# Gate columns of the modulation moved from TensorE to VectorE, with keys, values and heads interleaved

**Profiler page.** How to read it: one execution, slowest core, us unless ns; L and a number is a source line. 1 busy time by engine, 2 the same in 40 slices (tenths; PEclk the granted TensorE clock), 3 DMA queues, 4 the chain that set the end, 5 groups by cost and what they waited for, 6 DMA issues and landing times.

```text
span 843.4 us, 13180 instructions; the slowest of 8 cores (837.7 to 843.4 us)
## 1 busy us (share of the span) xinstructions
PE 812.0 (96%) x5054; PEld 732.1 (87%) x5054; DVE 407.1 (48%) x686; ACT 276.4 (33%) x403; POOL 76.0 (9%) x77
## 2 busy tenths in 40 slices
PE   3799999999999999999999999999999999999995
PEld 1499999999998888888888888888999999988994
DVE  2556979967352214212422232322533557578663
ACT  1256767676341103111310130111334332235240
POOL 1025534300000000000000000000100000000011
PEclk9689999999999999999999999999999999999997
DMA  8989867546560003100310030002395433346741
GB/s 246 333 257 293 239 223 223 176 143 207 159 194 3 1 1 100 51 1 1 101 50 1 1 98 28 1 0 75 106 316 170 181 127 94 111 170 222 201 134 53
DMA packets 30445, 107.32 MB, mean 127 GB/s; under 512 B 3612, under 2 KB 3868, under 8 KB 29616
## 3 DMA queue, kind: packets, MB, share of 16 engines
q1 hardware_dynamic: 27072, 91.70, 35.8%
q0 software_dynamic: 3312, 14.78, 4.9%
HBM read 97.15 MB, written 9.32 MB: 126 GB/s over the span
## 4 chain that ended last, share of the span: by engine, by line
PE 88%; DMA 4%; DVE 3%; issue 2%; SPq 1%; ACT 1%; POOLq 0%; DVEq 0%; ACTq 0%; POOL 0%
PE blk L882 37%; PE blk L921 28%; PE blk L898 8%; PE side L997 5%; DMA mod_b<-w_mod 2%; PE side L970 2%; DMA wlo_raw<-w_units 2%; PE side L1037 1%; PE blk L854 1%; SPq L479 1%; PE side L1035 1%; ACT whi L661 1%; PE side L1016 1%; DVE wlo L1219 1%; PE side L1057 1%
## 5 line engine op out<-in xcount | busy, mean ns | idle before, releaser
L882 PE MATMUL blk<-whi,hrem 128*128 128x512 f32 x896 | 283.2, 393 | 0.0
L882 PEld LDWEIGHTS blk<-whi,hrem 128*128 128x128 f32 x896 | 168.4, 188 | 36.2
L1219 DVE TENSOR_TENSOR wlo<-wlo_raw,whi 128x1024 fp32r<-128x1024 f32 x119 | 150.9, 1289 | 86.8 <-ACT whi L661 84.9
L882 PE MATMUL blk<-wlo,hrem 128*128 128x512 f32 x448 | 174.9, 390 | 0.0
L921 PE MATMUL blk<-hown,whi 128*128 128x272 f32 (+1 forms) x848 | 170.0, 296 | 0.0
L661 ACT ACTIVATE whi<-wlo_raw 128x1024 fp32r<-128x1024 f32 x119 | 122.6, 1051 | 80.7 <-DMA wlo_raw<-w_units 80.4
L921 PEld LDWEIGHTS blk<-hown,whi 128*128 128x128 f32 x848 | 136.6, 188 | 0.2
L1315 DVE SCALAR_TENSOR_TENSOR kslot<-blk,ew,kslot 128x256 fp32r<-128x256 f32 x56 | 27.0, 482 | 214.9 <-ACT vslot L712 214.9
L921 PE MATMUL blk<-hown,wlo 128*128 128x272 f32 (+1 forms) x424 | 127.6, 301 | 0.6 <-DVE stage L1310 0.6
L710 ACT ACTIVATE kslot<-blk,ew 128x256 fp32r<-128x256 f32 x56 | 26.6, 474 | 257.6 <-PE blk L882 242.4
L882 PEld LDWEIGHTS blk<-wlo,hrem 128*128 128x128 f32 x448 | 84.3, 188 | 17.0
(11 more groups left out here) (267 smaller groups left out, 1005.6 us busy)
## 6 DMA issues: line engine op xcount, KB each, us to landing
wlo_raw<-w_units SPq DMA_DIRECT2D x119, 512.0 KB, 4.5
hrem_raw<-x_rem SPq DMA_DIRECT2D x14, 512.0 KB, 7.3
mod_a<-w_mod SPq DMA_DIRECT2D x12, 512.0 KB, 14.7
own_d<-stage SPq DMA_DIRECT2D x20, 272.0 KB, 5.4
wlo_end_raw<-w_units SPq DMA_DIRECT2D x9, 512.0 KB, 5.7
run_state<-state POOLq DMA_DIRECT2D x4, 514.0 KB, 5.5
state_d<-run_state POOLq DMA_DIRECT2D x4, 514.0 KB, 4.5
Sh<-state_d POOLq DMA_DIRECT2D x4, 514.0 KB, 4.8
```

Of the source, the lines that this page charges most:

```text
L882: last = nc.tensor.matmul(b[:, c, :], hrem[l][:, 2 * s.g + c, K, :], w_part(r, n)[:, k * 512:(k + 1) * 512], start=(K == 0 and q == 0), st ...
L1219: nc.vector.tensor_tensor(w_part(1, n), w_raw(n), w_part(0, n).bitcast(F32), ALU.subtract).then_inc(w_split, 1)
```

**Timings so far.**

- median of 3: 845.19 us (843.72 to 845.23)
- profiled execution: 845.01 us
- span of its slowest core: 843.4 us
- TensorE busy: 812.0 us (96%)
- VectorE busy: 407.1 us (48%)
- ScalarE busy: 276.4 us (33%)
- DMA: 107.32 MB, mean 127 GB/s

**Computes.**

```python
mod_ctx = jax.nn.silu(c_ctx)[None] @ w_ada[l] + b_ada[l]
mod_lat = jax.nn.silu(c) @ w_ada[l] + b_ada[l]
...
shift, scale, gate = jnp.split(mod, 3, axis=-1)
h = rmsnorm(x, norm_g) * (1 + scale[:, None]) + shift[:, None]
q, k, v, o, z_a, g_if, u, v_b, z_b, g_a, g_b = split_cols(h @ w_in)
...
merged = jax.nn.sigmoid(g_a) * (y_a @ w_proj_a) + jax.nn.sigmoid(g_b) * (y_b @ w_proj_b)
return x + gate[:, None] * (merged @ w_out), Cn, nn_, mn
```

**Modification.** The gate third leaves the steps and TensorE. The silu values are stored to DRAM and loaded back as rows on every partition; each of eight 128x1024 tiles of transposed gate weights is multiplied with them and summed along the row on VectorE, for either modulation vector. These dots stand at steps 2 to 7 of the late part. Keys and values of each head follow each other, and the hooks begin at step 5 of the late part and are spread to step 15. The GpSimd queue loads `qT`, the states and the `o` gates a step or more earlier and `uz` later. The 16 modulation units share a semaphore by twos, and TensorE waits for both of a pair.

```diff
-    order += [(k, j) for k in ("vb", "kT", "v") for j in range(4)]
-    order += [("pb", 0), ("pb", 1), ("gate", 0), ("pb", 2), ("gate", 1), ("pb", 3)]
-    order += [(k, j) for k in ("pa", "out") for j in range(4)]
+    order += [("vb", j) for j in range(4)] + [(k, j) for j in range(4) for k in ("kT", "v")]
+    order += [(k, j) for k in ("pb", "pa", "out") for j in range(4)]
...
-        (-2, "mix", 0), (-2, "mix", 1), (-2, "mix", 2), (-2, "mix", 3), (-1, "mix", 4), (-1, "mix", 5), (-1, "mix", 6), (-1, "mix", 7),
-        (0, "scores", 0), (0, "cscores", 0), (1, "heads", 0), (2, "scores", 1), (2, "turn", 0), (2, "cden", 0), (3, "heads", 1),
-        (4, "scores", 2), (4, "turn", 1), (4, "cheads", 0), (5, "heads", 2), (6, "scores", 3), (6, "turn", 2), (7, "heads", 3),
-        (8, "turn", 3), (8, "ckeys", 0), (9, "cstate", 0), (10, "gate", 0)]:
-    HOOKS[_v + _at].append((_name, _arg))
+        (5, "scores", 0), (6, "mix", 0), (6, "mix", 1), (6, "mix", 2), (6, "mix", 3), (6, "heads", 0),
+        (7, "mix", 4), (7, "mix", 5), (7, "mix", 6), (7, "mix", 7), (7, "turn", 0), (7, "scores", 1), (8, "heads", 1),
+        (9, "turn", 1), (9, "scores", 2), (10, "heads", 2), (11, "turn", 2), (11, "scores", 3), (11, "cscores", 0),
+        (12, "heads", 3), (12, "cden", 0), (13, "cheads", 0), (13, "turn", 3), (14, "ckeys", 0), (15, "cstate", 0)]:
+    HOOKS[LATE + _at].append((_name, _arg))
...
+GATE_DOTS = {2: [0], 3: [1, 2], 4: [3, 4], 5: [5], 6: [6], 7: [7]}
+LATE_UNIT = STEPS[LATE].units[0]
+GATE_LOADS = {LATE_UNIT + 4: [0, 1], LATE_UNIT + 5: [2, 3], LATE_UNIT + 10: [4], LATE_UNIT + 11: [5], LATE_UNIT + 12: [6], LATE_UNIT + 14: [7]}
+GATE_BUFS = 4
...
+                    if n == LATE_UNIT + 4:
+                        sp.wait_ge(csil_stored, 16)
+                        sp.dma_start(csil_rows, csil_d.rearrange("p k j -> (p k) j").unsqueeze(0).broadcast_to([P, D, 2])).then_inc(csil_loaded, 16)
+                    for k in GATE_LOADS.get(n, []):
+                        if k >= GATE_BUFS:
+                            sp.wait_ge(gate_dots, k - GATE_BUFS + 1)
+                        sp.dma_start(gate_w[k % GATE_BUFS], w_gate[k]).then_inc(gate_loaded[k % GATE_BUFS], 16)
...
-                    pe.wait_ge(m_loaded[m], 16)
+                    pe.wait_ge(m_loaded[m // 2], 32)
...
-                    if s.kind == "gate":
-                        for uu, n in enumerate(s.units):
-                            pe.wait_ge(w_split, n + 1)
-                            for k in range(2):
-                                K = 2 * uu + k
-                                at = C0 + 4 * K
-                                for r in (1, 0):
-                                    last = nc.tensor.matmul(b[:, 0, :], few[:, at:at + P], w_part(r, n)[:, k * 512:(k + 1) * 512],
-                                                            start=(K == 0 and r == 1), stop=(K == KT - 1 and r == 0))
-                            last.then_inc(w_used, 1)
...
+                def gate_dot(k):
+
+                    dve.wait_ge(csil_loaded, 16)
+                    dve.wait_ge(gate_loaded[k % GATE_BUFS], 16 * (k // GATE_BUFS + 1))
+                    col = 2 * KT + k
+                    if k:
+                        dve.wait_ge(gate_dots, k)
+                    for j in range(2):
+                        last = nc.vector.scalar_tensor_tensor(out=gate_w[k % GATE_BUFS] if j else products, in0=gate_w[k % GATE_BUFS], scalar=1.0, in1=csil_rows[:, :, j],
+                                                              op0=ALU.mult, op1=ALU.mult, accum_out=modT[:, col, j:j + 1])
+                    last.then_inc(gate_dots, 1)
...
+                    for k in GATE_DOTS.get(i - LATE, []):
+                        gate_dot(k)
```

More of the change, by code:

```diff
@@ L61, in make_steps @@
     order += [(k, j) for k in ("ga", "gb") for j in range(4)] + [("kv", h) for h in range(H)]
-    order += [(k, j) for k in ("vb", "kT", "v") for j in range(4)]
-    order += [("pb", 0), ("pb", 1), ("gate", 0), ("pb", 2), ("gate", 1), ("pb", 3)]
-    order += [(k, j) for k in ("pa", "out") for j in range(4)]
+    order += [("vb", j) for j in range(4)] + [(k, j) for j in range(4) for k in ("kT", "v")]
+    order += [(k, j) for k in ("pb", "pa", "out") for j in range(4)]
     for kind, j in order:
-        n = 4 if kind in ("gate", "kv") else 2
+        n = 4 if kind == "kv" else 2
         units = list(range(unit, unit + n))
@@ L107 @@
 HOOKS = {i: [] for i in range(len(STEPS) + 1)}
-_v = FIRST["v"]
 for _at, _name, _arg in [
-        (-2, "mix", 0), (-2, "mix", 1), (-2, "mix", 2), (-2, "mix", 3), (-1, "mix", 4), (-1, "mix", 5), (-1, "mix", 6), (-1, "mix", 7),
-        (0, "scores", 0), (0, "cscores", 0), (1, "heads", 0), (2, "scores", 1), (2, "turn", 0), (2, "cden", 0), (3, "heads", 1),
-        (4, "scores", 2), (4, "turn", 1), (4, "cheads", 0), (5, "heads", 2), (6, "scores", 3), (6, "turn", 2), (7, "heads", 3),
-        (8, "turn", 3), (8, "ckeys", 0), (9, "cstate", 0), (10, "gate", 0)]:
-    HOOKS[_v + _at].append((_name, _arg))
+        (5, "scores", 0), (6, "mix", 0), (6, "mix", 1), (6, "mix", 2), (6, "mix", 3), (6, "heads", 0),
[3 more added lines that the diff above has]
+    HOOKS[LATE + _at].append((_name, _arg))
 Y_TILES = ((0, P), (P, 2 * P), (2 * P, TOK))
 Y_BANKS = (2, 0, 1)
-YA_AFTER = (("cheads", 0), ("turn", 2), ("turn", 3))
-YA_TILES = ((0, 4), (4, 6), (6, 8))
+YA_AFTER = (("cheads", 0), ("turn", 3))
+YA_TILES = ((0, 6), (6, 8))
+GATE_DOTS = {2: [0], 3: [1, 2], 4: [3, 4], 5: [5], 6: [6], 7: [7]}
+LATE_UNIT = STEPS[LATE].units[0]
+GATE_LOADS = {LATE_UNIT + 4: [0, 1], LATE_UNIT + 5: [2, 3], LATE_UNIT + 10: [4], LATE_UNIT + 11: [5], LATE_UNIT + 12: [6], LATE_UNIT + 14: [7]}
+GATE_BUFS = 4
 CONST = {}
@@ L140, in build @@
     w_mod = given("w_mod", [MOD_UNITS, P, UNIT])
+    w_gate = given("w_gate", [KT, P, D])
     w_if = given("w_if", [P, KT, N_IF])
@@ L156, in build @@
     own_d = nc.dram_tensor("own_d", [len(OUT_TO), P, KT, TOK], F32, kind="Internal").ap()
+    csil_d = nc.dram_tensor("csil_d", [P, KT, 2], F32, kind="Internal").ap()
     state_d = nc.dram_tensor("state_d", [H, P, 2, HT, DE], F32, kind="Internal").ap()
@@ L189, in build @@
         C0 = KT * 2 * N_IF
-        CE = C0 + KT * 4
-        few = sb(top, "few", [P, CE - 4 + P], F32R)
+        few = sb(top, "few", [P, C0 - 2 * N_IF + P], F32R)
         few_if = [few[:, 0:C0].rearrange("p (k r n) -> p k r n", k=KT, r=2)[:, :, r, :] for r in range(2)]
-        few_c = [few[:, C0:CE].rearrange("p (k r n) -> p k r n", k=KT, r=2)[:, :, r, :] for r in range(2)]
         modT = sb(top, "modT", [P, 3 * KT, 2])
@@ L271, in build @@
         sel = sb(late, "sel", [H, H, P])
-        gate_rows, bsr = same_place(late, ("gate_rows", [4, 2 * 512], F32), ("bsr", [P, H, TOK], F32))
+        bsr = sb(late, "bsr", [P, H, TOK])
         wsT = sb(late, "wsT", [P, H, P])
@@ L281, in build @@
         den = sb(late, "den", [P, 4, 2])
-        zs = [sb(late, f"zs{s}", [P, 2, TOK]) for s in range(2)]
+        zs_both = sb(late, "zs", [P, 2, 2, TOK])
+        zs = [zs_both[:, s, :, :] for s in range(2)]
         vss = sb(late, "vss", [P, 2, OWNC + 1])
@@ L300, in build @@
         xown = qT
+        gate_w = [t[:, :, :].rearrange("p k t -> p (k t)")[:, b * D:(b + 1) * D] for t in (yT, mg_sum) for b in range(2)]
+        csil_rows = haT[:, :, :].rearrange("p k t -> p (k t)")[:, 0:2 * D].rearrange("p (f j) -> p f j", j=2)
+        products = zs_both[:, :, :, :].rearrange("p s f t -> p (s f t)")[:, 0:D]
         late.close()
@@ L311, in build @@
         w_loaded = [sem(f"w_loaded{s}") for s in range(RING)]
-        m_loaded = [sem(f"m_loaded{n}") for n in range(MOD_UNITS)]
+        m_loaded = [sem(f"m_loaded{n}") for n in range(MOD_UNITS // 2)]
         m_used = sem("m_used")
@@ L317, in build @@
         const_loaded, more_const_loaded, c_loaded, wif_loaded = sem("const_loaded"), sem("more_const_loaded"), sem("c_loaded"), sem("wif_loaded")
-        c_sig, c_zero, c_silu, c_hi, c_split, wif_hi, wif_split = (
-            sem(n) for n in ("c_sig", "c_zero", "c_silu", "c_hi", "c_split", "wif_hi", "wif_split"))
+        c_sig, c_zero, c_silu, wif_hi, wif_split = (sem(n) for n in ("c_sig", "c_zero", "c_silu", "wif_hi", "wif_split"))
+        csil_stored, csil_loaded, gate_dots = sem("csil_stored"), sem("csil_loaded"), sem("gate_dots")
+        gate_loaded = [sem(f"gate_loaded{b}") for b in range(GATE_BUFS)]
         rows_taken, mod_turned, mod_made = sem("rows_taken"), sem("mod_turned"), sem("mod_made")
@@ L458, in block_read @@
                 return stage_act if by_act else stage_dve, staged_before(s.i - FIRST["q"] + 1, by_act)
-            if s.kind == "gate":
-                return rows_taken, PAIRS + s.j + 1
             if s.kind == "kv":
@@ L478, in load_mod @@
                     for m in range(PER_PAIR * j, PER_PAIR * (j + 1)):
-                        sp.dma_start(w_mod_at(m), w_mod[m]).then_inc(m_loaded[m], 16)
```

(59 more changed lines are left out.)

**After the run.** New time over old: 1.0123, so slower.

The change made the kernel slower: 854.42 us (median; 853.48 to 856.84) against 844.46 us, a ratio of 1.0123 with a 95% interval of 1.0098 to 1.0148. The profiled execution took 856.84 us; the span of its slowest core was 855.2 us, against 843.4 us before.

The account below looks back on a forecast made before the run. TensorE was taken to bound the kernel in the late stage, from 590 us on. Sum: 845.2 - 8.1 (gate work removed) + 1.0 (late stage) + 1.3 (start) = 839.4 us, range 836.0 to 843.5.

Parts of the forecast that it names:

- The removed work: Late stage, TensorE: 32 gate matmuls (7.4 us) and eight small transposes (0.7 us) come off the path, -8.1 us.
- the late stage's term: Late stage: products on VectorE and moved head work, put together with idle time partly regained in later projection steps, +1 us.
- The price of one: VectorE, late stage: each 128x1024 multiply-and-sum priced like a 1.22 us subtraction of the same size, sixteen about 20 us.
- the doubt that a dot blocks the queue: VectorE, late stage: most products fit, but a dot blocks the queue ahead of a later split; no separate size.
- The start, +1.3 us: First products: TensorE waits for modulation loads in pairs, the next unit about 1.6 us later; taken as +1.3 us.
- The strongest way to the other side: Late stage: 5 MB more on full DMA engines, late weight units, TensorE stops some 9 us, 847 us; slower 0.08.
- The gain expected from steps relieved of head work: Steps of the later projections lose head work; part of TensorE's about 1.7 us idle there comes back.

**Why the prediction was wrong.**

The forecast was 839.4 us, faster; measured were 854.42 us, slower by 1.23%.

**The removed work was right, as far as the runs show it.** 32 gate matmuls 0.23 us apart and eight transposes, 8.1 us, were to leave TensorE's path. They did: TensorE ran 5014 matmuls and transposes instead of 5054. No run removed them alone, but with two things in the changed kernel put into another order (told below) the four cores without a late wait over 1.3 us took 832.7 to 834.7 us, and the cores of the kernel before 837.7 to 843.4 us. In the changed kernel itself the slowest core's span is 11.8 us longer all the same, since TensorE is idle 14.0 us more and the work left to it took 5.9 us longer.

**The step that failed is the late stage's term, +1.0 us** for the products on VectorE and the new places of the head work. It measured some 12 us of added waits of TensorE and up to 5.9 us of longer work, most of that the slow clock behind the waits. It was reckoned by averages: 20 us of products into steps in which VectorE was busy 2 to 6 us of 10. The price of one was right (1.22 us), and so was the doubt that a dot blocks the queue, but no size was given to it. From 595 us on, TensorE waited 6.9 us for the scaled spatial weights, 3.1 us before the context denominators, 2.4 and 1.7 us for late splits and 0.6 us for a side bank, 14.7 us, where it had waited 2.6 us before.

**The main cause of the measured loss is the order in which two short pieces of work stand in their queues.** With the changed kernel's transfers and dots all kept, but the scaling of the spatial weights put first in its iteration of VectorE and the context denominators put ahead of head 3's products, the kernel took 843.4 us against 854.36 us for the changed kernel on the same chip (0.9983 and 1.0131 of the kernel before). Two chains lie in it:

- The scaling of the spatial weights stands last in VectorE's iteration, behind head work, two splits and a dot. A weight unit came so late that ScalarE waited 9.41 us for it; it had waited 7.03 us for one in the kernel before, where TensorE did not stop. Now dots stood behind the split of that unit, SyncE's queue stood 8.2 us for a dot with the further units behind it, a unit issued after that came so late that ScalarE waited 6.86 us, and all this arrived at the scaling, for which TensorE waited 6.9 us. With the last four gate tiles on GpSimd's queue the second lateness was gone on every core, the wait before the mixing was 1.7 us on the slowest core and 3.7 us at most, and the ratio was 1.0084. With the scaling alone put first the ratio was 1.007; 2.3 us of waiting were left a little later, before head 0, so some of it is VectorE's lack of time.
- The context denominators followed head 3 directly and wanted the bank of PSUM, where the matmuls leave their results, that it had just filled and that VectorE had to empty first: 3.1 us on every core. This is in the new order of the hooks and has nothing to do with the gate; the kernel with no gate work has it too. Ahead of head 3 the wait was gone, with 1.0038 of the time before.

**Neither the bytes nor VectorE's time is the cause by itself.** With the tiles loaded but no products the ratio was 1.0037, with the products on other data but no loads 1.0032, with both 1.0123, and with no gate work at all 1.0007. The wait before the mixing was 0 in the first, up to 1.8 us in the second, and up to 6.9 us with both.

**The clock was no term of the sum.** Behind the stops of 6.9 and 3.1 us the granted clock was 0.50, the 1.2 GHz level, for 5.6 and 4.7 us of matmuls, and behind the second 0.74 for 2.0 us more; as an estimate (busy time times the missing share) this cost 2.8 and 2.9 us. In the kernel before, the stage from 590 to 790 us ran at 1.00. That is most of the 5.9 us of longer work. The Trainium skill, page "TensorE: Matmul & The Clock Gate", section "What's actually happening" in Part 1, says that the throttled state is the default and that activity releases it. The trace agrees, with 0.50 right after the stop and, with TensorE busy again, 0.99 from 672 us on.

**The start, +1.3 us, was not borne out.** The modulation loads waited for in pairs were to delay the first product by about that. It came at 41.43 us instead of 40.06 us on the slowest cores, which looks right, but with the same pairs and no gate work the eight cores began it at 39.86 us on average, before at 39.66 us. Over the nine profiled executions that wait in pairs this average lies between 39.45 and 40.89 us. So a few tenths of a microsecond can be laid on the pairs; the rest changes from run to run, the kernel before was profiled once, and no run undid the pairs alone.

**The strongest way to the other side was nearer than the forecast.** It had units landing late in a stretch of full DMA engines, TensorE stopping some 9 us, and 847 us. The lateness came (DMA share 0.96 from 620 to 630 us and 1.00 from 640 to 650 us, where it had been 0.97 and 0.50), but it was 12 us of added waits and the slow clock on top, and the rival named neither the scaling, nor the queue that stands for a dot, nor the bank, whose 3.1 us need no late data. The gain expected from steps relieved of head work was not seen either: with no gate work at all the kernel was level with the one before, as the 3.1 us, some 1.7 us of slow clock behind them and waits of 1.3 and 0.8 us used up most of the 8.1 us.

The Trainium skill, page "DMA: Bandwidth & Descriptors", section "Issuing engines are not separate DMA queues", states that transfers from any engine run on the same 16 DMA engines and interleave. The traces agree: in the kernel with the last four gate tiles on GpSimd's queue, the two units that SyncE issued between 614 and 619 us, while GpSimd's queue moved 1.6 MB of queries and a state, took 13.0 and 13.7 us to land, where the median of all units was 4.4 us. What moving the four tiles to that queue took away was the wait of SyncE's queue for a dot, and with it the late unit near 650 us.

**What to carry to other kernels.**

When work moves to an engine that is half idle, list what else stands behind it in that engine's fixed order and when the bottleneck engine needs each of those; an average of free time says nothing about the one result that comes last in the iteration. Put first in an iteration what the bottleneck wants at its end, and keep a load that waits for this engine out of the queue that feeds the next weights. When hooks are spread anew, check for each which bank the hook before it has just filled.

**What the runs showed of the hardware that was not expected.**

- A stop of 3.1 us on TensorE was enough for the half clock: 0.50 over the next 4.7 us of matmuls and 0.74 over 2.0 us more. So that stop cost some 6.0 us in all. With the two orders changed, a stop of 2.3 us was followed by 0.76 over 2.1 us and 0.60 over 3.0 us, while the 2.4 us stop at 637 us in the changed kernel was followed by 1.00.
- The cores of one execution differed widely under the same program: the wait before the mixing was 1.2 us on core 6 and 6.9 us on core 5, their spans 838.5 and 855.2 us, where the kernel before had 837.7 to 843.4 us. The slowest of eight sets the time, so a chain that depends on when transfers land costs what it costs on the unluckiest core.
